# First two conditioning vectors by column halves, and the first gate and up products in two half depths

## What was changed

`w_cond` for the two vectors now comes by halves of the columns: the eight loads are (vector 1, half 0), rows in two loads of four groups, then (vector 0, half 0), then the second halves, as `FIRST` lists them. The last load is split in two. VectorE sums each load into one half of `acc` or `brow`, each sum waiting for the one before it. Behind the third load's sums it makes the scale of the first half of the features, behind the fourth the shift, and moves its share of `hF`. TensorE runs depth steps 0 to 3 of the first gate and up products on those (`first_step(0)`), and steps 4 to 7 after the second half. The cast of the first weight chunk waits for the third load instead of the sixth. VectorE and ScalarE change places in the moves of `hF`.

```diff
--- before.py
+++ after.py
@@ -139,7 +139,8 @@
 
 SQ1 = {1: (0,), 2: (1, 2), 3: (3,)}
 
-H0 = {0: ("act", 1), 1: ("act", 2), 2: ("dve", 1), 3: ("dve", 2), 4: ("act", 3), 5: ("act", 4), 6: ("dve", 3), 7: ("dve", 4)}
+H0 = {0: ("dve", 1), 1: ("dve", 2), 2: ("act", 1), 3: ("act", 2), 4: ("dve", 3), 5: ("dve", 4), 6: ("act", 3), 7: ("act", 4)}
+FIRST = [(1, 0, 0), (1, 0, 1), (0, 0, 0), (0, 0, 1), (1, 1, 0), (1, 1, 1), (0, 1, 0), (0, 1, 1)]
 
 RES_AT = {1: (1, 7, 12, 18), 2: (1, 4, 6, 9, 11, 14, 16, 19)}
 
@@ -244,6 +245,7 @@
         d_ob = [Land(sem("ob%d" % i)) for i in range(8)]
         d_om = [Land(sem("om%d" % i)) for i in range(4)]
         d_mw = [Land(sem("mw%d" % i)) for i in range(3)]
+        d_last = sem("ld_last")
         d_mk, d_cs = Land(sem("mk")), Land(sem("cs"))
 
 
@@ -350,6 +352,7 @@
 
         stg_off = (24576, 32768, 40960, 0, 8192, 16384, 65536, 73728)
         stg = [at("stg%d" % i, [128, 2, D], F32, R + o) for i, o in enumerate(stg_off)]
+        stq = [t[:].rearrange("p k (h c) -> p (k h) c", c=512) for t in stg]
         hF2 = at("hF2", [128, 8, TB], BF16, R + 36864)
         fw.append(at("fw5", [128, 2048], BF16, R + 45056))
         acc = at("acc", [128, D], F32, R + 49152)
@@ -521,14 +524,25 @@
                 mt.then_inc(s_mod, 1)
                 modn[0] += 1
 
-            def shift_matmuls(banks):
-
-                for hf in range(2):
-                    P.wait_ge(s_acc, 31 + hf)
-                    for c in range(4 * hf, 4 * hf + 4):
-                        mt = P.matmul(bank(banks[hf])[:, c:c + 1], lhsT=brow[:, c * 128:(c + 1) * 128], rhs=onesf[:, 0:1], start=True, stop=True)
-                    mt.then_inc((s_modh, s_mod)[hf], 1)
-                modn[0] += 1
+            def first_sums(v, hf, b, ready, done):
+
+                P.wait_ge(s_acc, ready)
+                for c in range(4 * hf, 4 * hf + 4):
+                    mt = P.matmul(bank(b)[:, c:c + 1], lhsT=(acc if v else brow)[:, c * 128:(c + 1) * 128], rhs=onesf[:, 0:1], start=True, stop=True)
+                mt.then_inc(done, 1)
+
+            def first_step(hf):
+
+                w3 = FW[0, 0][0][:].rearrange("p (k c) -> p k c", c=256)
+                P.wait_ge(FW[0, 0][1], FW[0, 0][2])
+                P.wait_ge(s_sh0, 2)
+                for b in range(2):
+                    for kk in range(4 * hf, 4 * hf + 4):
+                        if b == 0:
+                            P.wait_ge(s_hev if H0[kk][0] == "act" else s_hev0, H0[kk][1])
+                        mt = P.matmul(bank(b), lhsT=w3[:, kk, b * 128:(b + 1) * 128], rhs=hF[:, kk, :], start=(kk == 0), stop=(kk == 7))
+                    if hf:
+                        mt.then_inc((s_gate, s_up)[b], 1)
 
             def mods_free():
                 if modn[0]:
@@ -546,15 +560,10 @@
                 elif j:
                     P.wait_ge(s_osq, OI[j - 1, 1, NBK[j - 1] - 1, b])
                     P.wait_ge(s_ob, OI[j - 1, 1, NBK[j - 1] - 1, b])
-                elif p == 0:
-                    P.wait_ge(s_modc, 1)
                 q = NQ["F", j, i]
                 for kk in range(8):
                     if f == 0:
-                        if q == 0:
-                            P.wait_ge(s_hev if H0[kk][0] == "act" else s_hev0, H0[kk][1])
-                        else:
-                            P.wait_ge(s_hev, hev(q, kk))
+                        P.wait_ge(s_hev, hev(q, kk))
                     mt = P.matmul(bank(b), lhsT=w3[:, kk, 0:128], rhs=h[:, kk, :], start=(kk == 0), stop=(kk == 7))
                 mt.then_inc(s_gate, 1)
 
@@ -568,8 +577,6 @@
                 elif j:
                     P.wait_ge(s_osq, OI[j - 1, 1, NBK[j - 1] - 1, b + 1])
                     P.wait_ge(s_ob, OI[j - 1, 1, NBK[j - 1] - 1, b + 1])
-                elif p == 0:
-                    P.wait_ge(s_modc, 2)
                 for kk in range(8):
                     mt = P.matmul(bank(b + 1), lhsT=w3[:, kk, 128:256], rhs=h[:, kk, :], start=(kk == 0), stop=(kk == 7))
                 mt.then_inc(s_up, 1)
@@ -839,10 +846,17 @@
             P.wait_ge(d_ident, 16)
             norm_T(0, (0, 1, 2, 3), (X0, X1, Y0, Y1))
             P.wait_ge(s_setup, 3)
-            mod_matmuls(1, (0,))
-            shift_matmuls((1, 3))
+            first_sums(1, 0, 0, 8, s_modh)
+            first_sums(0, 0, 1, 16, s_modh)
+            first_step(0)
+            first_sums(1, 1, X0, 24, s_mod)
+            first_sums(0, 1, X1, 32, s_mod)
+            modn[0] = 2
             for j in range(NJ):
                 for p, (f, i) in enumerate(SEQ[j]):
+                    if j == 0 and p == 0:
+                        first_step(1)
+                        continue
                     gate(j, f, i, p)
                     if i == NBK[j] - 1:
                         behind(j, 2 * f)
@@ -1071,11 +1085,10 @@
 
             for tt in range(4):
                 x_square(0, tt)
-            A.wait_ge(s_modc, 1)
-            A.wait_ge(s_sh0, 1)
-            h_move(0, (0, 1), hF, 0)
+            A.wait_ge(s_sh0, 2)
+            h_move(0, (2, 3), hF, 0)
             A.wait_ge(s_modc, 2)
-            h_move(0, (4, 5), hF, 0)
+            h_move(0, (6, 7), hF, 0)
             for j in range(NJ):
                 for p, (f, i) in enumerate(SEQ[j]):
                     if i == 0:
@@ -1521,30 +1534,59 @@
 
             for tt in range(4):
                 x_eps(0, tt)
-            V.wait_ge(d_stg[0].h, 16)
-            V.wait_ge(s_setup, 5)
-            mod_sum(1, 0, stg[0])
-            for tt in range(4):
-                x_norm(0, tt)
-            for q in range(1, 4):
-                V.wait_ge(d_stg[q].h, 16)
-                mod_sum(1, q, stg[q])
-            for q in range(4):
-                V.wait_ge(d_stg[4 + q].h, 16)
-                mod_sum(0, q, stg[4 + q])
-                if q == 1:
-                    mod_fin(1, (0,))
-            V.wait_ge(s_modc, 1)
-            V.wait_ge(d_cols, 32)
-            for hf, done, fin in ((0, s_modh, s_sh0), (1, s_mod, s_modc)):
-                V.wait_ge(done, hf + 1)
+            def first_sum(k):
+
+                v, hf, kq = FIRST[k]
+                dst = (acc if v else brow)[:, hf * 512:(hf + 1) * 512]
+                V.wait_ge(d_stg[k].h, 16)
+                for i in range(4):
+                    kk = 4 * kq + i
+                    if k == 7 and i == 2:
+                        V.wait_ge(d_last, 16)
+                    if kk == 0:
+                        V.tensor_scalar(out=dst, in0=stq[k][:, i], scalar1=ca[:, 0:1], scalar2=None, op0=ALU.mult).then_inc(s_acc, 1)
+                    else:
+                        V.wait_ge(s_acc, 4 * k + i)
+                        V.scalar_tensor_tensor(out=dst, in0=stq[k][:, i], scalar=ca[:, kk:kk + 1], in1=dst, op0=ALU.mult, op1=ALU.add).then_inc(s_acc, 1)
+
+            def first_scale(hf, b, ready, value, fin):
+
                 c = slice(4 * hf, 4 * hf + 4)
-                V.tensor_tensor(out=sh_col[:, 0, c], in0=bank((1, 3)[hf])[:, c], in1=bcol[:, 0, c], op=ALU.add).then_inc(fin, 1)
-                V.wait_ge(fin, hf + 1)
-                for dc in (4 * hf + 2, 4 * hf + 3):
+                V.wait_ge(ready, value)
+                V.scalar_tensor_tensor(out=a_col[:, 0, c], in0=bank(b)[:, c], scalar=1.0, in1=bcol[:, 1, c],
+                                       op0=ALU.add, op1=ALU.add).then_inc(s_setup, 1)
+                colsum[0] += 1
+                V.wait_ge(s_setup, colsum[0])
+                V.tensor_tensor(out=a_col[:, 0, c], in0=a_col[:, 0, c], in1=npre[:, 0, c], op=ALU.mult).then_inc(fin, 1)
+                V.wait_ge(fin, 1)
+
+            def first_shift(hf, b, ready, fin):
+
+                c = slice(4 * hf, 4 * hf + 4)
+                V.wait_ge(ready, 2)
+                V.tensor_tensor(out=sh_col[:, 0, c], in0=bank(b)[:, c], in1=bcol[:, 0, c], op=ALU.add).then_inc(fin, 1)
+                V.wait_ge(fin, 2)
+                for dc in (4 * hf, 4 * hf + 1):
                     V.wait_ge(s_tT, dc // 2 + 1)
                     V.tensor_scalar(out=hF[:, dc, :], in0=bank16(X0 + dc // 2)[:, dc % 2 * 512:dc % 2 * 512 + 512], scalar1=a_col[:, 0, dc:dc + 1],
                                     scalar2=sh_col[:, 0, dc:dc + 1], op0=ALU.mult, op1=ALU.add).then_inc(s_hev0, 1)
+
+            V.wait_ge(s_setup, 5)
+            first_sum(0)
+            for tt in range(4):
+                x_norm(0, tt)
+            first_sum(1)
+            first_sum(2)
+            V.wait_ge(d_cols, 32)
+            first_scale(0, 0, s_modh, 1, s_sh0)
+            first_sum(3)
+            first_shift(0, 1, s_modh, s_sh0)
+            first_sum(4)
+            first_sum(5)
+            first_sum(6)
+            first_scale(1, X0, s_mod, 1, s_modc)
+            first_sum(7)
+            first_shift(1, X1, s_mod, s_modc)
             for j in range(NJ):
                 for p, (f, i) in enumerate(SEQ[j]):
                     if i == 0:
@@ -1608,7 +1650,7 @@
 
                 t, land, _ = FW[0, c]
```

(10 more changed lines are left out.)

## The program it belongs to

```python
c_act = jax.nn.silu(c)                                      # (B, 1024)
mod = (c_act @ w_cond[layer] + b_cond[layer])[:, None, :]   # w_cond f32, 1024 x 9216
sh1, sc1, gt1, sh2, sc2, gt2, sh3, sc3, gt3 = jnp.split(mod, N_MOD, axis=-1)
h = _rmsnorm(x, norm_pre[layer, 0]) * (1.0 + sc1) + sh1
y = _swiglu(h, ffn_w_in[layer, 0], ffn_w_out[layer, 0])     # gate, up = split(h @ w_in)
x = x + FFN_RES_WEIGHT * gt1 * _rmsnorm(y, norm_post[layer, 0])
# then the token mixer and a second feed-forward, in the same way
```

## Where the time went without the edit

| | |
|---|---|
| time before, median of 3 executions | 2490.96 us (2488.07 to 2491.73) |
| profiled execution: its time, its span | 2514.03 us, 2513.0 us |
| spans of cores 0 to 7 in it | 2485.0, 2480.7, 2481.3, 2482.3, 2480.7, 2484.4, 2513.0, 2511.3 us |
| mean granted TensorE clock, cores 0 to 7 | 0.993, 0.994, 0.994, 0.999, 0.999, 0.995, 0.986, 0.986 |
| busy on the slowest core | TensorE matmul 97%, VectorE 55%, ScalarE 37%, GpSimd 8% |
| chain that ended last, by engine | TensorE 87%, DMA 7%, VectorE 2%, issue 2% |
| core 0, 30 to 40 us | TensorE busy 2.98 us, VectorE 8.20 us, DMA share 0.99 and 1.00 |
| core 0, 60 to 80 us | TensorE busy 19.43 us, DMA share 0.75 |

### Its profile

One profiled execution on the slowest core, in us unless ns is written; L12 is line 12 of the kernel. 1 busy time (PEld: TensorE's weight loads), 2 busy tenths in 40 slices (PEclk: granted clock), 3 DMA queues, 4 the chain that ended last, 5 costly groups with the idle time before them and its releaser, 6 DMA issues.

```text
span 2513.0 us, 41549 instructions; the slowest of 8 cores (2480.7 to 2513.0 us)
## 1 busy us (share of the span) xinstructions
PE 2438.2 (97%) x13057; PEld 1169.3 (47%) x13314; DVE 1389.2 (55%) x2535; ACT 926.5 (37%) x1649; POOL 206.2 (8%) x292
## 2 busy tenths in 40 slices
PE   4999999999899999999999999999999999999998
PEld 2444444444444444444444444444444444444444
DVE  5752446545278377287386386386486475434243
ACT  2311221222444545445445445444444434222221
POOL 1001100000010110111101100100101001000000
PEclk9999889999999999999999999999999999999999
DMA  9999768869799889889889756666655755865653
GB/s 264 231 254 242 221 144 223 228 169 302 217 235 247 226 208 254 231 199 268 227 207 257 218 188 209 210 194 211 217 200 189 228 166 176 278 216 189 218 192 122
DMA packets 136306, 545.20 MB, mean 217 GB/s; under 512 B 16416, under 2 KB 18720, under 8 KB 123552
## 3 DMA queue, kind: packets, MB, share of 16 engines
q1 hardware_dynamic: 120688, 440.20, 54.7%
q0 software_dynamic: 6192, 43.00, 12.7%
q10 hardware_dynamic: 9216, 59.33, 7.7%
HBM read 516.78 MB, written 94.37 MB: 243 GB/s over the span
## 4 chain that ended last, share of the span: by engine, by line
PE 87%; DMA 7%; DVE 2%; issue 2%; ACT 0%; SPq 0%; DVEq 0%; POOL 0%; ACTq 0%; POOLq 0%
PE psum_all L598 22%; PE psum_all L558 21%; PE psum_all L574 21%; PE psum_all L627 4%; PE psum_all L724 4%; PE psum_all L620 4%; DMA wf_s<-fw 3%; PE psum_all L636 2%; DMA fw<-w_ffn 2%; PE psum_all L504 2%; DMA stg<-w_cond 1%; PE psum_all L638 1%; DVE Sf L1291 1%; DMA fw<-wf_s 1%; PE psum_all L612 1%
## 5 line engine op out<-in xcount | busy, mean ns | idle before, releaser
L598 PE MATMUL psum_all<-fw,act 128*128 128x512 bf16 x2252 | 539.8, 387 | 17.0 <-DMA fw<-w_ffn 5.0
L558 PE MATMUL psum_all<-hF,fw 128*128 128x512 bf16 x2240 | 543.8, 384 | 4.3 <-issue 1.3
L574 PE MATMUL psum_all<-hF,fw 128*128 128x512 bf16 x2234 | 543.7, 384 | 3.8 <-issue 1.3
L906 ACT ACTIVATE tg<-psum_all 128x512 f32<-128x512 f32 x352 | 209.9, 596 | 712.6 <-PE psum_all L558 695.3
L1174 DVE SCALAR_TENSOR_TENSOR tg<-tg,psum_all 128x512 f32<-128x512 f32 x352 | 240.7, 684 | 288.4 <-ACT tg L906 285.7
L598 PEld LDWEIGHTS psum_all<-fw,act 128*128 128x128 bf16 x2288 | 222.4, 99 | 284.4 <-issue 67.9
L558 PEld LDWEIGHTS psum_all<-hF,fw 128*128 128x128 bf16 x2288 | 220.5, 99 | 261.0 <-issue 34.9
L574 PEld LDWEIGHTS psum_all<-hF,fw 128*128 128x128 bf16 x2288 | 220.0, 99 | 260.3 <-issue 33.1
L1180 DVE SCALAR_TENSOR_TENSOR act<-tg,psum_all 128x512 bf16<-128x512 f32 x352 | 241.0, 685 | 81.2 <-PE psum_all L574 75.2
L1191 DVE TENSOR_TENSOR ob<-psum_all,G 128x512 f32<-128x512 f32 x112 | 74.8, 686 | 144.0 <-ACT tg L913 143.1
L913 ACT ACTIVATE tg<-psum_all 128x512 f32<-128x512 f32 x128 | 75.8, 599 | 197.0 <-PE psum_all L598 180.2
(11 more groups left out here) (162 smaller groups left out, 2389.2 us busy)
## 6 DMA issues: line engine op xcount, KB each, us to landing
fw<-wf_s SPq DMA_DIRECT2D x320, 512.0 KB, 6.9
mw<-wm_s ACTq DMA_DIRECT2D x53, 1024.0 KB, 9.7
fwe<-wf_s SPq DMA_DIRECT2D x96, 512.0 KB, 4.4
stg<-w_cond SPq DMA_DIRECT2D x36, 1024.0 KB, 15.7
xre<-x SPq DMA_DIRECT2D x40, 512.0 KB, 12.4
wf_s<-w_ffn POOLq DMA_DIRECT2D x17, 1024.0 KB, 15.3
fw<-w_ffn POOLq DMA_DIRECT2D x32, 512.0 KB, 13.9
wf_s<-fw SPq DMA_DIRECT2D x32, 512.0 KB, 20.4
```

The lines of the kernel that those rows point to most:

```text
L558: mt = P.matmul(bank(b), lhsT=w3[:, kk, 0:128], rhs=h[:, kk, :], start=(kk == 0), stop=(kk == 7))
L574: mt = P.matmul(bank(b + 1), lhsT=w3[:, kk, 128:256], rhs=h[:, kk, :], start=(kk == 0), stop=(kk == 7))
L598: mt = P.matmul(bank(tt), lhsT=acts[i][:, f, tt * 128:(tt + 1) * 128], rhs=wt[:, (f - f0) * 512:(f - f0 + 1) * 512], start=(f == 0), stop= ...
L906: A.activation(out=tg[(gi - 1) % 2][:], in_=bank(2 * (p % 2)), func=AF.Tanh, scale=0.5).then_inc(s_tanh, 1)
```

## Measured

New time over old: 1.0026, so close to no change.

The changed kernel took 2496.9 us (median of 11) against 2490.93 us before: ratio 1.0026, 95% interval 1.0018 to 1.0035, so 4.5 to 8.7 us slower. The forecast was 2497.0 us and slower. Ratios leave out the executions that a lower clock slowed on some cores, while the medians hold them, so a ratio isn't quite the quotient of the medians.

The account below looks back on a forecast made before the run. The prediction took TensorE to stand idle at the head until VectorE's sums end. Terms 6.7 + 3.4 − 1.7 − 1.8 = +6.6 us, about 0.6 perhaps absorbed, gave 2497.0 us, range 2492.3 to 2500.3.

Parts of the forecast that it names:

- the sums' end: VectorE's sums of w_cond at the head, core 0: forecast to end near 50.1 us instead of 41.67.
- the tail behind them: From the last sum to the end of the first gate and up products: 6.45 us instead of 8.25, 1.8 less.
- The forecast end of the first up product: End of the first gate and up products, 49.92 us before on core 0: forecast 6.6 us later, all terms summed.
- Waits between dependent sums: VectorE's sums each wait for their forerunner: pitch 0.93 instead of 0.66 us, some 25 steps, 6.7 us lost.
- Shift and moves of the first half between the sums: On VectorE between sums: 1.85 us for TensorE's column sums plus an estimated 1.55 for shift and two moves, 3.4 lost.
- Waits for loads that vanish: VectorE's waits for loads during its sums at the head: forecast to vanish, 1.7 us gained.
- Half of the depth behind the last sum: First gate and up products need only half their depth behind VectorE's last sum: 1.8 us gained.
- 0.6 us absorbed by the later wait for weights: TensorE's later wait of 4.5 us for weights may absorb about 0.6 us of the delay.
- the split last load counts for nothing: Last w_cond load, split in two: expected to bring no gain because VectorE comes to it late; no size given.

## Afterwards

### Why the prediction was right in the number, and what it had left out

**The main cause.** The 6.0 us are two delays that run side by side, either of which is enough for most of the loss. VectorE's chain of sums became 7.3 us longer (core 0: 25.2 to 32.5 us), and the last load of `w_cond` landed 5.7 us later on core 0 (38.8 to 44.5; 6.1 in the mean), which also holds back the weight casts that wait for the loads. The lateness of the loads goes in part with their rows of 2 KB instead of 8 and in part, as it seems, with the earlier cast of the first weight chunk. In the changed kernel with rows of 8 KB put back, the chain set the head and left the last product pair of the first job 5.3 us later than before; with half of the sums left out instead, the late loads left it 4.4 us later; both gave 6.85, and with both edits made it was 1.2, the last load then still being 3.6 us late. The chain is the larger and ends last, so it sets the head; taking it away ends the sums 4.3 us earlier but gives back only 2.5 us at that pair, because the loads stand behind it.

**The sum of the forecast.** It gave the sums' end as 8.4 us later; that was 8.07 us on core 0 and 8.4 in the mean. It gave the tail behind them as 1.8 us shorter; on core 0 it went from 8.25 to 6.72 us, 1.5 shorter. The forecast end of the first up product, +6.6, was +6.5. That the total came out within 0.1 us of the measured 6.0 is in part luck: one term was 1.4 us too large, and a late first load (0.7 us) and the unpriced loads behind it were left out. By its terms:

- *Waits between dependent sums, forecast 6.7 us.* Oversized. The forecast added the 0.17 us that another dependent pair shows, taken behind the full 0.76 us of an instruction, and got a pitch of 0.93 for some 25 steps. Here the gap is 0.09 to 0.10: four sums took 3.31 us, a pitch of 0.855 against 0.66, and there are 28 such steps: 0.19 × 28 = 5.3 us. With these waits alone put into the kernel before, the sums became 3.1 us later and not 5.3, since 1.7 us of waits for loads absorb the first part, which leaves 3.6; the kernel took 1.0009 of the time before (0.9999 to 1.0019). The Trainium skill, page Perfetto Trace Analysis, section Optimizing Scalar/DVE Operations, says that the write-acknowledgement half of an instruction overlaps with the next one. The rows agree: 0.75 us in length at a pitch of 0.66 when the next need not wait for it.
- *Shift and moves of the first half between the sums, forecast 3.4 us.* Right: a wait of 2.09, then 0.16, 0.18 and 1.00 us.
- *Waits for loads that vanish, −1.7.* Right: VectorE waits for a load only before its first sum. But that first load came late itself, its sum starting at 17.21 instead of 16.48, which the forecast hadn't in it and which made up for half of the oversized waits.
- *Half of the depth behind the last sum, −1.8.* The size was right, 1.5 on core 0, and from the end of the sums to the start of the third product 8.58 − 6.49 = 2.1 in the mean. The reason was half right. With the early half depth put back behind the last sum this stretch was 7.49 us, so the depth is worth 1.0 of the 2.1, and at the end of the first job only about 0.4. That the rest comes from column sums and moves of half the width is argued, not run. The depth gives so little for two reasons. Put back, its matmuls run partly while TensorE would wait for the second shift (they start 1.8 to 2.2 us behind the end of the sums, by core, against 3.1). And TensorE is slow behind the wait for the sums in either order: in the changed kernel, at a granted clock of 0.50 (1.2 GHz), eight matmuls took 3.60 us on core 0, and the next eight 2.20 instead of 1.73; it reached the fast pace 7.4 us behind the sums in the mean of all cores, against 6.4 with the depth put back.
- *0.6 us absorbed by the later wait for weights.* Not seen. The delay was +6.5 at the first up product and +6.85 at the last pair of the first job; the wait comes behind that pair, near 224 us, and was 3.5 us before and 5.3 after (mean of cores 0 to 5, one profile of each). It grew and absorbed nothing.

**The step that was missing.** The forecast said that the split last load counts for nothing, since VectorE comes to it late. That holds: VectorE came 3.6 us after it. But the forecast took the loads to land when they did before and never priced the shorter rows. With the loads of the kernel before cut into twice as many of 2 KB rows and all else as it was, that kernel took 1.0023 of its time (1.0014 to 1.0032), 5.7 us more. The queue that issues them shows it first: 0.62 to 0.71 us for a load before, 3.6, 3.3 and 5.4 us for the last three after, two of which are only half as large. In the Trainium skill, page Perfetto Trace Analysis, section What "DMA-bound" means, an issuing track that is solid DMA slices is one of the signs of a DMA-bound stretch, and large descriptors are the remedy; its section DMA Optimizations names batching small transfers into larger ones, such as 2 KB into 4 or 8 KB. The trace agrees: on core 0 the SP queue issues the loads from 3.4 to 31.9 us nearly without a gap, against 3.5 to 9.1 us before. The runs agree in direction as well: in the kernel before, rows of 2 KB made the last load 4.8 us later in the mean and the seventh 1.8, and in the changed kernel rows of 8 KB made it 2.7 us earlier. The other part of the lateness in the changed kernel isn't from the rows: with long rows and the cast of the first weight chunk still early, the last load landed 3.4 to 3.6 us later than before in the mean (41.2 us on core 0, 2.5 later, with half of the sums). The cast is the likely cause, since the fifth load came on time and the sixth, with the cast in flight, 3.0 us later; it wasn't run alone.

**What each relief was worth.** Moving the first shift behind the next piece of sums took the 2.09 us out of VectorE's chain; the sums ended 1.5 us earlier, the last pair of the first job came 1.9 us earlier, and the time was 1.0025 of that before, which can't be told from 1.0026. Leaving half of the sums out ended them 4.3 us earlier and still gave 1.0023 (1.0012 to 1.0033): TensorE waited for weights instead.

**What stays open.** By the 89th pair, at 538 us, the changed kernel stood 8.5 us behind the one before, in one profile of each, while the times say 6.0 (4.5 to 8.7); the waits for weights around 224 us, 1.8 us longer, make up the difference between 6.85 and 8.5 in that profile, but whether they really add to the loss can't be settled from this. Nor were the short rows told apart from the larger number of transfers, nor the earlier weight cast run alone.

### What to carry to other kernels

Before a load is cut by columns so that work can start sooner, price both what the cut does to the loads (rows of 2 KB instead of 8 made the last one 2.7 us later here in the changed kernel and 4.8 in the one before) and what it does to the consumer's order (sums that no longer alternate between two accumulators cost 0.19 us each). When a stage is relieved and the time stays, look for the second chain that ends at nearly the same moment: a two-by-two of runs, each cause taken out alone and both together, shows what one run can't. Check in the trace that each run really takes its cause out: here the long rows took away under half of the loads' delay. A number that comes out right to 0.1 us is no proof of the terms behind it.

### What the runs showed of the hardware

A VectorE instruction of 128x512 f32 lasted 0.75 us, was followed after 0.66 us by one that didn't wait for it, and after 0.855 us by one that did. Matmuls of 128x512 took 0.45 us each behind an idle stretch, at a granted clock of 0.50 (1.2 GHz), and 0.216 us each (1.73 us for eight) at 1.00 (2.4 GHz); taking eight of them out of the slow stretch gave back 1.0 us at the next product and about 0.4 us at the end of the job, as three of the next eight then ran slow on core 0. In one run the first six stood 0.42 us apart though the profile gives a clock of 1.00 for them, so there the pace told the slow stretch and the clock's figure didn't. On core 0 a transfer of 1 MB held the SP queue for 0.62 to 0.71 us with rows of 8 KB, and for up to 6.0 us with rows of 2 KB.
